# A decoder layer on 8 cores: the residual kept by channel from the output projection on

## The chip, the cores and the metric

The kernel runs on the 8 cores of one Trainium2 chip, all with the same program: core b takes prompt sequence b (2048 tokens) and 16 of the 128 sample sequences (128 tokens), 2176 tokens in all, and nothing is exchanged. The metric is the device time in microseconds of the slowest core.

## The reference, cut to what matters

One layer of width D = 1024, two request groups, then a final RMSNorm:

```
mod = silu(c) @ w_ada + b_ada                     # sh1, sc1, gt1, sh2, sc2, gt2, each per sequence and channel
h = rmsnorm(x, g_norm1) * (1 + sc1) + sh1
... projections, spatial gating, causal convolution, merge of two branches ...
x = x + gt1 * (merged @ w_o)
h = rmsnorm(x, g_norm2) * (1 + sc2) + sh2
gate, up = split(h @ w_ffn_in)                    # D_FF = 2816
x = x + gt2 * ((silu(gate) * up) @ w_ffn_out)
y = rmsnorm(x, g_final)
```

The gates gt1, gt2 and the scales and shifts are one vector of 1024 channels for all prompt tokens of a core, and one for each sample sequence of 8 tokens. Matmuls are in bf16, sums and norms in f32.

## The kernel before, in words

Five engine programs are written out by hand and joined by semaphores: `pe_program` (TensorE), `act_program` (ScalarE), `dve_program` (VectorE), `pool_program` (GpSimd) and `sp_program` (DMA issue). Nothing plans the order: each engine runs its list in order. The 2176 tokens are 17 tiles of 128 (`NTT`), and five blocks (`BLK`: 512, 512, 384, 384, 384; the last holds 256 prompt and the 128 sample tokens). Up to the merge everything is by channel (128 channels on the partitions, tokens along the row): weights are stationary and token blocks move. The merged sum is `SA`, [128, tile, 8, 128].

From the output projection on, the residual is by token. For each tile `pe_program` multiplies with the tile of `SA` stationary and 512 columns of w_o moving, 16 matmuls to a tile (helper `mm`, L376). VectorE multiplies the two PSUM banks by a gate row (`GT1`, all partitions alike) and adds x, tile `X1` (L919, twice 1024 columns). ScalarE squares the tile with a running sum (`n2a`), GpSimd raises the mean to -1/2 (`rsqrt`, L1329, L1331), ScalarE scales the tile into `XNB` (`n2b`), TensorE turns it by blocks of 128 x 128 through the identity (helper `tr`, L373), 136 turns in all, and VectorE and ScalarE put scale and shift on the turned batch (`modulate2`) and write `H2`, by channel again. `N2_AT` says behind which step each batch's halves are turned; the last batches fall into the first FFN units.

The gate rows are made by turning (`gate_row`): the gate is copied to `GX1` or `GX2`, turned eight times and copied to `GT1` or `GT2`, for prompt and sample, once in branch B and once in the FFN.

The FFN runs in two halves of 11 chunks of 128 channels (`NJ`). Each half first makes gate and up for 55 units (chunk, block) of `FFN_IN`, 16 matmuls each into two of the four PSUM pairs, with a silu on ScalarE and a product on VectorE; `H2` moves, the weight panels are stationary. The output projection of the half is by token again: 17 tiles, 22 matmuls of 512 columns each with the activation stationary, then gate row and sum as above. In the second half each tile is followed on ScalarE by a square with sum and a root, and on VectorE by a reciprocal of one column and one pass that scales the tile (`final`, L928 and L922); SP stores the tile.

Weights come as 89 panels through a ring of eight buffers (`WR`), loaded by GpSimd's queue in program order (`load`, `free`), in part before and in part behind its norm work. x is loaded again tile by tile by SP when the buffers come free. Engine helpers record all operations at one line, so groups are told by tile names: `ps` is PSUM, `X` the residual, `xnb` the normed tile, `gx` and `GT` the gate rows.

Of the kernel before, what the change touches and what calls it, by code (L numbers as in the profile page):

```python
# [5 lines left out]
F32 = mybir.dt.float32  # L6
# [16 lines left out]
R_BADA, R_BIN, R_G1, R_LVG, R_LVB, R_BPA, R_LCG, R_LCB, R_BPB, R_G2 = 0, 6, 12, 13, 14, 15, 16, 17, 18, 19  # L23
NVEC = 20
# [12 lines left out]
FFN_IN = [[(0, 0), (0, 1), (0, 2), (0, 3), (1, 0), (1, 1), (1, 2), (1, 3), (0, 4), (1, 4)] +  # L37
# [52 lines left out]
def xslot(tt):  # L90
    return tt + 9 if tt < 8 else tt - 8
# [21 lines left out]
def build():  # L113
# [9 lines left out]
    xc = din("xc", [T, D])  # L123
    ccT = din("ccT", [128, KC, 17])
# [8 lines left out]
    g_final = din("g_final", [1, D])  # L133
# [3 lines left out]
    y_out = dout("y", [T, D])  # L137
# [16 lines left out]
    ident32 = at("ident32", [128, 128], F32, o); o += 512  # L154
# [16 lines left out]
    epsT = at("epsT", [128, 1], F32, o); o += 32  # L171
# [110 lines left out]
    d_xr = [sem(f"d_xr{i}") for i in range(NTT)]  # L282
    d_gfb = sem("d_gfb"); d_y = sem("d_y")
# [1310 lines left out]
```

## Time and profile before

| what | value |
|---|---|
| median of 3 runs | 1207.44 us (1206.99 to 1207.98) |
| profiled execution: span of its slowest core, first to last instruction | 1203.0 us (all cores 1199.2 to 1203.0) |
| own time of that execution | not listed apart; the medians lie 4.4 us above the span |
| mean granted TensorE clock of the cores | 0.988 to 0.991 |
| chain that ended last | PE 84%, DMA 7%, DVE 3%, ACT 3% of the span |

Engines in the rows: PE is TensorE, PEld its weight loads, DVE VectorE, ACT ScalarE, POOL GpSimd. In brackets behind an instruction stands the idle time of its engine just ahead of it and what ended it. The clock is given as a share of the full 2.4 GHz. Times in a timeline are from the start of the span.

### The profile page before, as it was taken

Reading aid. Unit: us, or ns where it says so; the run is one execution under the profiler, and the core shown is the slowest. Engines: PE = TensorE matmul, PEld = TensorE weight load, DVE = VectorE, ACT = ScalarE, POOL = GpSimd, SP = SyncE. Lnnn points to the kernel's source line nnn. Section 1 sums busy time; section 2 is a strip of 40 time slices with the busy share of each in tenths; the row PEclk is TensorE's granted clock in tenths of the full one; section 3 lists DMA queues with packets and bytes.
Section 4 is the critical chain, followed back from the end, with each engine's and each line's share of the span. In section 5 each row is a group of like instructions: output and inputs, shape, how many; then the busy total and the mean of one; then the engine's idle time right before and its main releaser. Section 6 shows DMA issues by size and latency. Waiting matters only on the chain.

```text
span 1203.0 us, 19242 instructions; the slowest of 8 cores (1199.2 to 1203.0 us)
## 1 busy us (share of the span) xinstructions
PE 1132.6 (94%) x6974; PEld 625.6 (52%) x7058; DVE 567.7 (47%) x929; ACT 378.0 (31%) x610; POOL 148.4 (12%) x259
## 2 busy tenths in 40 slices
PE   1689999998999999999999999999999999999997
PEld 0356557554555555555555555555544455555443
DVE  1346456686874444344447652222254322222687
ACT  2344255542332555511126641111100011111222
POOL 3113000232662000011101111000000100000000
PEclk9889999999999999999999999999999999999999
DMA  9974892501521212455664046222200442120133
GB/s 182 231 184 70 175 215 48 136 22 37 96 54 19 36 36 36 111 129 88 98 131 129 1 70 110 35 36 40 36 1 1 63 78 36 31 35 14 72 121 122
DMA packets 43730, 95.25 MB, mean 79 GB/s; under 512 B 21588, under 2 KB 22868, under 8 KB 42968
## 3 DMA queue, kind: packets, MB, share of 16 engines
q0 software_dynamic: 13536, 51.39, 26.3%
q1 hardware_dynamic: 26360, 36.61, 10.1%
q10 hardware_dynamic: 3744, 6.03, 1.4%
q8 instruction: 59, 0.97, 0.3%
q14 instruction: 31, 0.25, 0.1%
HBM read 129.80 MB, written 17.04 MB: 122 GB/s over the span
## 4 chain that ended last, share of the span: by engine, by line
PE 84%; DMA 7%; DVE 3%; ACT 3%; issue 2%; POOL 1%; SPq 0%; DVEq 0%; ACTq 0%; POOLq 0%
PE ps L376 75%; PE ps L501 5%; DMA W<-wp 3%; PE ps L373 3%; DMA x<-xg 2%; ACT sqj L725 1%; DVE ps L919 1%; DMA xg<-stg 1%; DMA xin<-xc 1%; DVE X L919 1%; ACT xnb L725 1%; PE ps L496 0%; POOL rstd L1331 0%; ACT h L725 0%; ACT S L725 0%
## 5 line engine op out<-in xcount | busy, mean ns | idle before, releaser
L376 PE MATMUL ps<-h,W 128*128 128x384 bf16 (+1 forms) x1738 | 325.5, 348 | 5.5 <-DVE X L919 4.4
L376 PE MATMUL ps<-hT,W 128*128 128x384 bf16 (+1 forms) x1571 | 315.8, 349 | 8.1 <-DVE hT L925 3.8
L376 PEld LDWEIGHTS ps<-h,W 128*128 128x128 bf16 x1760 | 172.2, 98 | 155.9 <-issue 7.3
L376 PEld LDWEIGHTS ps<-hT,W 128*128 128x128 bf16 x1600 | 153.9, 98 | 133.7 <-issue 12.7
L919 DVE TENSOR_TENSOR act<-ps,sg 128x384 bf16<-128x384 f32 (+1 forms) x110 | 67.3, 612 | 255.2 <-PE ps L376 251.8
L725 ACT ACTIVATE sg<-ps 128x384 f32<-128x384 f32 (+1 forms) x110 | 58.6, 533 | 350.7 <-PE ps L376 350.6
L376 PE MATMUL ps<-W,act 128*128 128x512 bf16 x732 | 160.6, 379 | 0.8
L1293 POOL DMA_DIRECT2D W<-wp x86 | 46.5, 549 | 683.4 <-PE ps L376 660.5
L376 PEld LDWEIGHTS ps<-W,act 128*128 128x128 bf16 x748 | 73.2, 98 | 88.1
L725 ACT ACTIVATE sgt<-ps,vecT 128x384 bf16<-128x384 f32 (+1 forms) x80 | 49.4, 623 | 158.5 <-PE ps L376 124.4
L919 DVE TENSOR_TENSOR ps<-ps,GT 128x1024 f32<-128x1024 f32 x51 | 62.9, 1233 | 75.6 <-PE ps L376 75.6
L376 PE MATMUL ps<-S,W 128*128 128x384 bf16 (+1 forms) x320 | 65.4, 347 | 2.1 <-ACT S L725 2.1
L922 DVE SCALAR_TENSOR_TENSOR stg<-ps,vecT,sig 128x512 bf16<-128x512 f32 (+3 forms) x48 | 40.8, 864 | 52.8 <-PE ps L376 42.2
L919 DVE TENSOR_TENSOR X<-ps,X 128x1024 f32<-128x1024 f32 x51 | 62.5, 1225 | 6.5 <-DVE ps L919 2.9
L501 PE MATMUL ps<-W,hT 128*128 128x512 bf16 x272 | 64.3, 379 | 1.3 <-issue 1.3
L376 PE MATMUL ps<-nB,W 128*128 128x384 bf16 (+1 forms) x320 | 65.4, 347 | 0.0
L922 DVE SCALAR_TENSOR_TENSOR SA<-ps,vecT,sgt 128x384 bf16<-128x384 f32 (+1 forms) x40 | 26.8, 670 | 72.4 <-PE ps L376 40.2
L376 PE MATMUL ps<-W,SA 128*128 128x512 bf16 x264 | 59.4, 379 | 0.4
L922 DVE SCALAR_TENSOR_TENSOR ps<-ps,vecT,sgt 128x384 f32<-128x384 f32 (+1 forms) x40 | 27.1, 679 | 67.5 <-PE ps L376 67.5
L725 ACT ACTIVATE sqj<-X 128x1024 bf16<-128x1024 f32 x34 | 35.8, 1054 | 71.6 <-DVE X L919 71.5
L373 PE MATMUL ps<-ident,xn 128*128 128x128 f32 x136 | 21.5, 319 | 34.7 <-DVE xn L969 32.6
L725 ACT ACTIVATE tw<-taps,mask 128x384 bf16<-128x384 bf16 x80 | 42.2, 602 | 25.6 <-PE ps L376 25.6
(107 smaller groups left out, 970.1 us busy)
## 6 DMA issues: line engine op xcount, KB each, us to landing
W<-wp POOLq DMA_DIRECT2D x82, 512.0 KB, 8.8
X<-xc SPq DMA_DIRECT2D x17, 512.0 KB, 16.1
y<-X SPq DMA_DIRECT2D x17, 512.0 KB, 2.6
xin<-xc SPq DMA_DIRECT2D x15, 512.0 KB, 8.9
xg<-stg ACTq DMA_DIRECT2D x8, 576.0 KB, 11.4
x<-xg SPq DMA_DIRECT2D x8, 576.0 KB, 10.4
adaw<-wada POOLq DMA_DIRECT2D x4, 1024.0 KB, 25.0
taps<-wp POOLq DMA_DIRECT2D x3, 512.0 KB, 12.5
```

The costliest lines, as they stand in the source:

```text
L373: return e.transpose(out, in_, ident32)
L376: return e.matmul(out, lhsT=lhsT, rhs=rhs, start=k == 0, stop=k == last)
L501: ins = e.matmul(o_, lhsT=hT[:, k, tt * 128:(tt + 1) * 128], rhs=wide(n)[:, k % 4, :], start=False, stop=k == KC - 1)
L725: return e.activation(out=out, in_=in_, func=func, **kw)
L919: return e.tensor_tensor(out=out, in0=in0, in1=in1, op=op)
L922: return e.scalar_tensor_tensor(out=out, in0=in0, scalar=scalar, in1=in1, op0=op0, op1=op1)
L1293: e.dma_start(out=dst, in_=wp[n][:, 0:w]).then_inc(d_w[n % NRING], 16)
```

## The change

The residual is kept by channel, in five block tiles `X1[b]` [128, 8, w]. The output projection and the FFN's output are made with the weights stationary and the tokens moving, 40 units (block, 128 channels) each, into one bank a unit: 8 or 11 matmuls of 512 or 384 columns. The gate is then one number a partition: one pass multiplies and adds x; the sample columns of the last block have two passes of their own, with the gates of the 16 sequences. For the norm, ScalarE squares each unit, GpSimd adds the eight squares of a block, a matmul of all ones in f32 sums over the partitions and leaves the sum in every partition, ScalarE takes the root, VectorE the reciprocal (of a whole width of 512 or 384, in halves) and the product by chunks, ScalarE puts on scale and shift. Gate rows, their turns and the norm's turns go. The order of the first ten FFN units, the weight panels' layout and count (93), the load of x (host-turned `xt`, five DMAs) and the layout of y are changed to suit. The final norm is done the same way behind the second half's output; there the last block's end is split between VectorE and GpSimd.

```diff
-FFN_IN = [[(0, 0), (0, 1), (0, 2), (0, 3), (1, 0), (1, 1), (1, 2), (1, 3), (0, 4), (1, 4)] +
+FFN_IN = [[(j, st) for st in range(NST) for j in range(2)] +
...
+N2_ONES = [9, 17, 25, 33, 40]
+N2_ROOT = [10, 18, 26, 34, 41]
+N2_RECIP = {10: [(0, 0)], 11: [(0, 1)], 18: [(1, 0)], 19: [(1, 1)], 26: [(2, 0)], 27: [(2, 1)], 34: [(3, 0)], 35: [(3, 1)],
+            42: [(4, 0), (4, 1)]}
+N2_CHUNK = {8 * b + 12 + c: [(b, c)] for b in range(4) for c in range(8)}
+N2_CHUNK.update({40: [(3, 4), (3, 5)], 41: [(3, 6), (3, 7)], 42: [], 43: [(4, 0), (4, 1), (4, 2)], 44: [(4, 3), (4, 4), (4, 5)],
+                 45: [(4, 6), (4, 7)]})
...
+        def norm2_sum(b):
...
+            e.wait_ge(p_ac2, ac_after(b, KC - 1))
...
+            mm(bank(4 + b % 2)[:, 0:w], ones32, AC[b % 2][:, 0:w], 0, 0).then_inc(pe_ss2, 1)
...
+        for q in range(NOU):
+            b, d = divmod(q, KC)
...
+            if q >= 4:
+                e.wait_ge(v_x1, q - 3)
+            for k in range(KC):
+                ins = mm(bank(q % 4)[:, 0:w], cols(n)[:, k, (d % 2) * 128:(d % 2 + 1) * 128], SA[:, t:t + nt, k, :], k, KC - 1)
             ins.then_inc(pe_o, 1)
...
+            if q in N2_ONES:
+                norm2_sum(N2_ONES.index(q))
...
+            for r in range(NOU):
+                d, st = out_unit(hb, r)
...
+                if i >= 4:
+                    e.wait_ge(v_fo, i - 3)
...
+                for j in range(NJ):
+                    ins = mm(bank(4 + i % 4)[:, 0:w], down(n)[:, j, :], actb(j)[:, l0:l0 + w], j, NJ - 1)
                 ins.then_inc(pe_fo, 1)
+                if hb == 1 and d == 1 and st >= 1:
+                    e.wait_ge(p_acf, ac_after(st - 1, KC - 1))
...
+                    mm(bank((st - 1) % 2)[:, 0:BLK[st - 1][1]], ones32, FAC[(st - 1) % 2][:, 0:BLK[st - 1][1]], 0, 0).then_inc(pe_ssf, 1)
...
+        def gated(b, d, bk, mi, done):
+
+            x, wp_ = X1[b][:, d, :], BLK[b][1] if b < NST - 1 else 256
+            ins = stt(x[:, 0:wp_], bank(bk)[:, 0:wp_], modc(mi, d), x[:, 0:wp_], ALU.mult, ALU.add)
+            if b == NST - 1:
+                ps = bank(bk)[:, 256:384]
+                n = seq.on(tt_(seqs(ps), seqs(ps), per_seq(mi, d), ALU.mult))
+                e.wait_ge(v_seq, n)
+                ins = tt_(x[:, 256:384], ps, x[:, 256:384], ALU.add)
+            ins.then_inc(done, 1)
...
+        def norm2(step):
+
+            for b, h in N2_RECIP.get(step, ()):
+                e.wait_ge(a_rt2, b + 1)
+                hw = BLK[b][1] // 2
+                rr = RR[b % 2][:, h * hw:(h + 1) * hw]
+                e.reciprocal(out=rr, in_=rr).then_inc(v_r2, 1)
+            for b, c in N2_CHUNK.get(step, ()):
...
+                ins = tt_(XM[i % 3][:, 0:w], X1[b][:, c, :], RR[b % 2][:, 0:w], ALU.mult)
+                ins.then_inc(v_xm, 1)
...
+        def final(b, step):
...
+            if step in (2, 3):
...
+                e.reciprocal(out=rr, in_=rr).then_inc(v_rf, 1)
                 return
...
+            for c in (2 * step - 8, 2 * step - 7):
+                x = X1[b][:, c, :]
+                stt(x, x, vcol(c, R_GF), FRR[b % 2][:, 0:w], ALU.mult, ALU.mult).then_inc(v_y, 1)
...
+        e.wait_ge(a_rtf, NST)
+        for h in range(2):
+            rr = FRR[0][:, 192 * h:192 * h + 192]
+            e.reciprocal(out=rr, in_=rr).then_inc(v_rf, 1)
+        e.wait_ge(a_xg, KC)
+        e.wait_ge(v_rf, 2 * NST)
+        for i in range(2):
+            tt_(X1[NST - 1][:, 4 * i:4 * i + 4, 192:384], XG_[:, 4 * i:4 * i + 4, 192:384],
+                FRR[0][:, 192:384].unsqueeze(1).to_broadcast([128, 4, 192]), ALU.mult).then_inc(v_y, 1)
...
+            e.tensor_tensor(out=ac[b % 2][:, 0:w], in0=first, in1=sq[(base + d) % 4][:, 0:w], op=ALU.add).then_inc(done, 1)
+
+        for b in range(NST):
+            for d in range(1, KC):
+                add_squares(b, d, SQ, AC, a_sq2, p_ac2, pe_ss2)
         for n in range(N_O + NRING, NPANEL):
             free(n)
             load(n)
...
+        for i in range(2):
+            e.tensor_tensor(out=X1[NST - 1][:, 4 * i:4 * i + 4, 0:192], in0=XG_[:, 4 * i:4 * i + 4, 0:192],
+                            in1=FRR[0][:, 0:192].unsqueeze(1).to_broadcast([128, 4, 192]), op=ALU.mult).then_inc(p_y, 1)
...
+            e.dma_start(out=X1[b].rearrange("p k t -> p (k t)"), in_=xt[:, x_col(b):x_col(b) + KC * BLK[b][1]]).then_inc(d_xr[b], 16)
```

On ScalarE the root of step n stands ahead of the square of unit n, and the scale and shift of a chunk behind it; in the FFN steps 40 on are the units p = 0, 1, ...

## Rows read from the trace of the kernel before

**Rows 1.** The page: busy us of each engine, share of the span, instructions.
```profile
PE 1132.6 (94%) x6974; PEld 625.6 (52%) x7058; DVE 567.7 (47%) x929; ACT 378.0 (31%) x610; POOL 148.4 (12%) x259
```

**Rows 2.** Timeline of TensorE, output projection and FFN head (start us, us, instructions).
```profile
610.28 1.46 PE L376 MATMUL ps<-S,W 128*128 128x384 bf16 x8
611.58 1.46 PE L376 MATMUL ps<-hT,W 128*128 128x384 bf16 x8
...
622.20 17.21 PE L376 MATMUL ps<-W,SA 128*128 128x512 bf16 x78
639.28 1.50 PE L373 MATMUL ps<-ident,xnb 128*128 128x128 f32 x12
640.61 3.62 PE L376 MATMUL ps<-W,SA 128*128 128x512 bf16 x15
644.65 1.50 PE L373 MATMUL ps<-ident,xnb 128*128 128x128 f32 x12 [0.43 <-ACT h L725]
...
697.13 3.61 PE L376 MATMUL ps<-h,W 128*128 128x512 bf16 x16 [1.58 <-DVE X L919]
...
733.56 0.55 PE L376 MATMUL ps<-cT,W 128*128 128x17 bf16 x16
```

**Rows 3.** Windows: us, busy PE, PEld, DVE, ACT, POOL, then PEclk: FFN output, tail.
```profile
1113.60:1194.40 80.80, 80.32 (x367) 36.38 (x372) 60.20 (x63) 24.39 (x49) 0.00 (x0) 1.00 0.25 98
1194.40:1203.00 8.60, 0.00 (x0) 0.00 (x0) 5.26 (x6) 1.44 (x3) 0.00 (x0) 0.80 0.45 183
```

**Rows 4.** Timeline of TensorE: the second gate row, and the second half's start.
```profile
546.41 1.06 PE L373 MATMUL ps<-ident,gx 128*128 128x128 f32 x8 [0.71 <-DVE gx L1175]
...
950.00 25.25 PE L376 MATMUL ps<-h,W 128*128 128x512 bf16 x121 [2.82 <-DVE X L919]
```

**Rows 5.** Timeline of the tail, all engines.
```profile
1195.79 1.23 DVE L919 TENSOR_TENSOR X<-ps,X 128x1024 f32<-128x1024 f32 x1
1196.93 0.15 DVE L928 RECIPROCAL rstd<-rstd 128x1 f32<-128x1 f32 x1
...
1199.01 1.28 DVE L922 SCALAR_TENSOR_TENSOR X<-X,rstd,gfb 128x1024 f32<-128x1024 f32 x1
...
y<-X SPq DMA_DIRECT2D x17, 512.0 KB, 2.6
```

**Rows 6.** Groups by line and form: count, busy us, mean ns.
```profile
L725 ACT ACT_TABLE_LOAD x24 | 30.8, 1283 | 16.3 <-DMA vecT<-vecs 7.7 <-PE ps L501 4.6 <-PE ps L376 3.6
...
L1395 POOL TENSOR_TENSOR nB<-ut,ug 128x384 bf16<-128x384 f32 x24 | 21.6, 913 | 11.3 <-DVE ut L922 11.3
...
L1395 POOL TENSOR_TENSOR nB<-ut,ug 128x512 bf16<-128x512 f32 x16 | 18.5, 1158 | 12.2 <-DVE ut L922 9.2 <-ACT ug L725 3.0
...
L922 DVE SCALAR_TENSOR_TENSOR ps<-ps,vecT,sgt 128x384 f32<-128x384 f32 x24 | 15.0, 625 | 33.1 <-PE ps L376 33.1
...
L922 DVE SCALAR_TENSOR_TENSOR ps<-ps,vecT,sgt 128x512 f32<-128x512 f32 x16 | 12.1, 759 | 34.4 <-PE ps L376 34.4
...
L922 DVE SCALAR_TENSOR_TENSOR ut<-ps,vecT,bt 128x128 f32<-128x128 f32 x8 | 2.7, 342 | 0.0
...
L928 DVE RECIPROCAL rstd<-rstd 128x1 f32<-128x1 f32 x17 | 2.6, 154 | 0.3 <-ACT rstd L725 0.3
...
L946 DVE TENSOR_SCALAR negm<-ident 2x1 f32<-2x1 f32 x2 | 0.3, 139 | 0.0
```

**Rows 7.** GpSimd's power of one column beside VectorE: its range, and one place.
```profile
L1331 POOL TENSOR_TENSOR rstd<-var,negh x51: 537/543/1321, 19.0 to 698.7; 128x1 f32<-128x1 f32 x51
...
258.88 1.22 DVE L919 TENSOR_TENSOR cvo<-cvo,lvb 128x1024 f32<-128x1024 f32 x1
...
259.20 1.32 POOL L1331 TENSOR_TENSOR rstd<-var,negh 128x1 f32<-128x1 f32 x1
```

**Rows 8.** The page's DMA issues: KB each, us to landing.
```profile
W<-wp POOLq DMA_DIRECT2D x82, 512.0 KB, 8.8
X<-xc SPq DMA_DIRECT2D x17, 512.0 KB, 16.1
```

More of the change, by code:

```diff
@@ L687, in pe_program @@
                     ins.then_inc(pe_fi, 1)
-                for bi, half in (n2_hooks(NTT + p) if hb == 0 else []):
-                    norm2_half(bi, half)
+                if hb == 0 and NOU + p in N2_ONES:
+                    norm2_sum(N2_ONES.index(NOU + p))
                 if hb == 0 and 10 <= p < 14:
@@ L693, in pe_program @@
                     ada_panel(6, 5, p - 10, cols(n))
[L694 to L711 removed]
+            e.wait_ge(a_fi, (hb + 1) * NFI)
@@ new lines, in modulate2 @@
+        def modulate2(step):
+            for b, c in N2_CHUNK.get(step, ()):
+                l0, w = BLK[b][0], BLK[b][1] if b < NST - 1 else 256
+                i = KC * b + c
+                e.wait_ge(v_xm, i + 1)
+                act(H2[:, c, l0:l0 + w], XM[i % 3][:, 0:w], AF.Identity, bias=modc(M_SH2, c), scale=modc(M_G2, c)).then_inc(a_h2, 1)
+        for q in range(NOU):
+            b, d = divmod(q, KC)
+            w = BLK[b][1]
+            root2(q)
+            e.wait_ge(v_x1, q + 1)
+            if q >= 4:
+                e.wait_ge(p_ac2, ac_after(*divmod(q - 4, KC)))
+            elif q == 0:
+                e.wait_ge(pe_lt, 33)
+            act(SQ[q % 4][:, 0:w], X1[b][:, d, :], AF.Square).then_inc(a_sq2, 1)
+            modulate2(q)
@@ L1246, in dve_program @@
+        e.wait_ge(v_ada, 3)
+        for q in range(NOU):
+            b, d = divmod(q, KC)
+            e.wait_ge(pe_o, q + 1)
+            if d == 0:
+                e.wait_ge(d_xr[b], 16)
+            gated(b, d, q % 4, M_GT1, v_x1)
+            norm2(q)
         for hb in range(2):
@@ L1407, in pool_program, with add_squares @@
             load(n)
-        for tt in range(NTT):
-            e.wait_ge(a_sq2, tt + 1)
-            rsqrt(34 + tt, ssum[:, 17 + tt:18 + tt], 1.0 / D, EPS, ALU.mult, ALU.add, p_rs2)
+        def add_squares(b, d, sq, ac, sqd, done, freed):
+            w, base = BLK[b][1], KC * b
+            e.wait_ge(sqd, base + d + 1)
+            if d == 1:
+                if b >= 2:
+                    e.wait_ge(freed, b - 1)
+                first = sq[base % 4][:, 0:w]
+            else:
+                e.wait_ge(done, ac_after(b, d - 1))
+                first = ac[b % 2][:, 0:w]
+            e.tensor_tensor(out=ac[b % 2][:, 0:w], in0=first, in1=sq[(base + d) % 4][:, 0:w], op=ALU.add).then_inc(done, 1)
+        for b in range(NST):
+            for d in range(1, KC):
+                add_squares(b, d, SQ, AC, a_sq2, p_ac2, pe_ss2)
         for n in range(N_O + NRING, NPANEL):
@@ L1530, in _weights @@
         put(N_V[pair], half(w_in[:, D:2 * D], h, 4 * kh, 4))
-        put(N_O + pair, half(w_o, h, 4 * kh, 4))
+        put(N_O + pair, col(w_o, c0))
     for j in range(FC):
```

424 lines of the change are left out of this document (174 added, 250 removed).

## The prediction

> **What bounds the kernel now.** I began with the page: TensorE is busy for 94% of the span, VectorE for 47%, GpSimd for 12% [rows 1]. So only what leaves TensorE's queue can shorten the time, and only what stops TensorE, or lies behind its last matmul, can lengthen it. TensorE's timeline shows what the output projection and the head of the FFN hold besides bf16 matmuls: ten groups of 12 and two of 8 turns, with idle time around them, 0.43 us ahead of the second group and 1.58 us ahead of the FFN's first matmul [rows 2]. Matmuls of 384 columns run back to back, 8 in 1.30 us, 0.1625 us each [rows 2]; the 374 of 512 columns of the last stage fill its window of 80.8 us, 0.216 us each, at a granted clock of 1.00 [rows 3]. Per column that is the same to about 1%, so turning the products round costs little: 312 matmuls more, at some 2.3 ns over the bare columns, is 0.7 us in all three products together. The tail, from the last matmul's end at 1194.3 to 1203.0, is 8.7 us [rows 3].
>
> **What is removed.** (a) From 622.2 to the end of the FFN's tenth unit, 733.7, are 111.5 us. The work that stays in it is 272 x 0.2156 + 64 x 0.2156 + 96 x 0.1625 = 88.0 us. The rest, 23.5 us, is 136 turns, 12 of them in 1.33 us (639.28 to 640.61), so 0.11 us each and 15.0 us, and waits and re-entries around them [rows 2]. (b) The four gate rows, 8 turns each: 4 x 0.9 us, a wait of 0.7 us ahead of the second, 0.7 us in smaller waits and re-entries, 5.0 us [rows 4]. (c) Between the first half's FFN output and the second half's input TensorE waits 2.8 us for the last tile's gate and sum [rows 4]; output products now use banks 4 to 7 and the input 0 to 3, so this goes. Together 31.3 us.
>
> **What is added, by price.** The next instruction on VectorE starts 0.09 us before the record of the last one ends [rows 5], so occupancy is the mean less 0.09. A gated sum from PSUM is as the product rows of 512 and 384: 0.66 and 0.53 us; of the last block, 256 + 128 + a dependent 128 (0.34 us a piece for 128 columns), 1.15 us. A norm chunk from SBUF, from the 1024-wide row (1.22 us) at the 1.05 ns a column that parts the rows of 512 and 384, is 0.60 and 0.46 us [rows 6, 7]; the last block's, with two sample steps, 1.3 us. GpSimd's sum of 512 or 384 is 1.16 or 0.91 us [rows 6]. Two prices no row shows:
> The **reciprocal** of 256 or 192 columns. The trace has it for one column, 154 ns, where a one-column scalar operation takes 139. From below it is an ordinary pass, 1.05 ns a column (0.33 and 0.26 us). From above, those 15 ns are paid in each column (3.9 and 2.9 us) [rows 6]. Neither row is nearer in width, so I take the middle, 8 ns a column: 2.1 and 1.6 us. The Trainium skill ("VectorE: DVE Perf Modes", the walkthrough of the 8-slice pipeline) says that a reciprocal is an iterative divide with a repeat count of 8. Read as 8 cycles a column it would give an estimate close to the middle; read as a chain with one result a cycle, the lower end and the first rival.
> The **ones-product** in f32. A turn moves 128 f32 columns in 0.11 us [rows 2], so 512 take 0.44; twice that, 0.88, if two f32 operands need double the passes of a copy. I take 0.65: five products over 2176 columns, 2.8 us. The skill's "FP8 and Floating Point Precision" (TensorE Precision Notes) gives four passes for true f32; by that the upper end holds and the sum is 1.6 us longer over both norms.
>
> **The port.** GpSimd's power of one column takes 0.54 us, but 1.32 us when a VectorE sum of two SBUF operands (258.88 to 260.10) is under way, and then ends 0.42 us after it [rows 7]. The chunk products and GpSimd's sums of squares are this pair, and they meet all through the new stage. No row shows VectorE behind GpSimd: from 0 to a whole GpSimd sum of 1.1 us for each. I take it as mutual. The skill ("SBUF — State Buffer", Who interferes with whom) says the pair of ports is locked by whoever starts first, against this change.
>
> **The stage.** Ahead of step 10 VectorE has only gated sums. From there to the FFN's sixth unit it holds 70 us: gated sums 21.5, chunks 27.3, reciprocals 4 x 2.1 + 6 x 1.6 = 18.0, FFN products 3.3. TensorE needs 41.5 + 19.0 + 2.8 = 63.3 us for the same steps. VectorE thus becomes the bound by 6 to 7 us, and it is bunched. Each ones-product stands one unit (1.73 or 1.30 us) behind the last unit of its block and waits for a chain: VectorE's backlog (up to 1.2), gated sum 0.7 (1.15 in the last), hand-over 0.2, square 0.5, GpSimd's sum 1.1, perhaps behind a chunk (0.6), hand-overs 0.2. That is 1.0 us of waiting for block 0, 2.7 for block 1 and 3.2 for each of the others: 13.3. Banks held by late gated sums: 2.5. At the FFN's head VectorE has 18.6 us of work in 19.0 of TensorE's, comes in about 3 us late, and ScalarE loads two more tables (1.28 us each) around the square root, with banks for two units only: 4.5. With the products 2.8: 23.1 us, against 23.5 removed there. (The table loads' price, and the width of the gated sums, are in [rows 6].) What covers the rest: x's blocks 2 to 4 (4.5 MB) are issued when the stage begins and first needed 29 us later (0.5 MB landed in a median of 16.1 us beside others); GpSimd's weight loads come behind its last sum, but the first is needed 30 us later and lands in 8.8; the last output panel, freed by the last input unit, is needed seven units, 16.6 us, later [rows 8].
>
> **The tail.** Within the last FFN output four ones-products cost 2.3 us and wait about 3 us for sums that lock and backlog make late: 5.3. Behind the last matmul: VectorE is 3.3 us late (in block 4 a step is 1.15 + 2 x 0.5 = 2.2 us against 1.79, with a 1.6 us reciprocal in two of them); gated sum 1.2, hand-over 0.2, square 0.5, hand-over 0.2, product 0.5 and 0.25 of latency, root 0.45 and 0.15, half a reciprocal 1.6: 8.35. Then the second half 1.6 and two products of 768 columns (1.7) on VectorE, GpSimd's second one (1.55) behind them: 13.2; store 2.7: 15.9 us (the old tail has the same store behind one scaled pass [rows 5]). Less 8.7, and with the 5.3: 12.5 us.
>
> **Sum.** 23.1 + 12.5 + 0.7 - 31.3 = +5.0 us on the profiled execution's span of 1203.0. Its median over three runs is 1207.4, the 4.4 us around the span staying, so 1212.
>
> **Rivals.** *Reciprocals are an ordinary pass.* For it: every other f32 operation of VectorE costs about 1 ns a column. Against: the 15 ns. VectorE sheds 14.5 us and falls to 55.6 of 63.3; the product waits fall to 5, head and banks to 1.7, so 9.5 in place of 23.1; the tail loses two times 1.3, 2 of backlog and 2 of waits, 6 left. 9.5 + 6 + 0.7 - 31.3 = -15.1: 1192. It decides below some 5 ns a column. This is the case on the other side, with a chance of 0.27. *GpSimd never makes VectorE wait*: [rows 7] show only the reverse. VectorE's backlog shrinks, 2.5 us in the stage and 3 in the tail: 1206.5; 0.13. *GpSimd becomes the bound*: its row adds a bf16 operand, here both are f32; a fifth more on 35 sums in each norm, all on the chain of the product waits, adds 5 us: 1217; 0.10. That nothing is saved on TensorE can't be: the turns leave its queue. Forecast 0.50.
>
> **The numbers.** About 0.2% (2.4 us) is what a measurement here tells from no change: faster ends at 1205.0, slower begins at 1209.9. Faster: all of the first rival, a third of the second, a little of the forecast, 0.34. Within: 0.15. Slower: 0.51. The range must hold the first rival and the third, 1190 to 1219; the forecast's own, by the prices' ends around the middle, is 1206 to 1219.
>
> **What would show it.** A reciprocal of 256 columns near 2.1 us, or near 0.35 (first rival); VectorE over 85% busy from step 10 to the FFN's sixth unit; TensorE idle 2 to 4 us ahead of each ones-product, with GpSimd's sum as what ended it; products of 0.44 to 0.88 us; chunk records longer than 0.69 us where GpSimd adds; the gap of 2.8 us gone; 16 us from the last matmul to the end. The prediction is wrong if TensorE runs through the stage without waits, or if the stage from the projection to the tenth unit is under 100 us.

## The result, and the profile after

After: 1220.82 us median of 4 runs (1219.08 to 1222.07), beside 1207.22 us (1206.69 to 1207.98) for the kernel before on the same chip: a ratio of 1.0106, interval 1.0093 to 1.0120 (the two medians alone give 1.0113). The change makes the kernel 13.6 us slower. The forecast was 1212.0 with a range to 1219: the direction was right, the size was not.

Executions in which one die, or two cores of it, ran at a lower clock and longer are left out of all comparisons, which leaves one execution for experiment 3 and two for experiment 2; the profiles of experiments 2 and 4 hold such a die and are read from the cores that were not disturbed.

To see where the time went I cut the span of every core at the same five events: the first matmul of the output projection, the first product of the condition (`cT`) behind it, the first and the last matmul of the last FFN output, and the end. Medians of the eight cores, in us (the upper of the two in the middle; the medians of the parts do not add up exactly to that of the span):

| part | before | after | difference | forecast |
|---|---|---|---|---|
| up to the output projection | 622.5 | 621.1 | -1.4 | -2.5 |
| projection to the first `cT` product | 111.5 | 121.2 | +9.7 | -0.4 |
| from there to the last FFN output | 378.2 | 373.3 | -4.9 | -5.3 |
| last FFN output | 80.7 | 85.3 | +4.6 | +5.3 |
| tail | 8.8 | 15.3 | +6.5 | +7.2 |
| span | 1202.3 | 1215.9 | +13.6 | +5.0 |

(The forecast's gate rows are split evenly over the first and the third part, as two of the four stand in each; its 0.7 us for more matmuls is in no row. The first part differs by up to 5 us between the cores of one run, so 1 us there means nothing.) Four parts came out within 1.1 us of the forecast, two of them by errors that cancel (below). The whole miss is in the stage from the projection on.

The page's engine line of the kernel after, which answers to [rows 1]:

```profile
PE 1127.0 (92%) x7020; PEld 630.1 (52%) x7092; DVE 566.5 (46%) x1040; ACT 388.7 (32%) x629; POOL 223.8 (18%) x300
```

TensorE is busy 5.6 us less in a span that is 15.8 us longer, so nothing was added to its queue on balance: it waits. VectorE's busy time hardly moved (567.7 us before), GpSimd's rose by 75 us. Where the waits are, the timeline of TensorE shows (core 2, the slowest; start, length, instructions, and in brackets the idle time ahead and what ended it), beside [rows 2]:

```profile
623.64 17.43 PE L354 MATMUL ps<-SA,W 128*128 128x512 bf16 x80
641.19 1.10 PE L354 MATMUL ps<-ac,ones 128*128 128x512 f32 x2
642.12 13.12 PE L354 MATMUL ps<-SA,W 128*128 128x512 bf16 x64
657.19 1.10 PE L354 MATMUL ps<-ac,ones 128*128 128x512 f32 x2 [1.95 <-POOL ac L1422]
658.13 7.96 PE L354 MATMUL ps<-SA,W 128*128 128x384 bf16 x48
666.86 2.76 PE L354 MATMUL ps<-SA,W 128*128 128x384 bf16 x16 [0.77 <-DVE x1b L905]
673.43 1.62 PE L354 MATMUL ps<-ac,ones 128*128 128x384 f32 x2 [3.81 <-POOL ac L1422]
674.85 8.79 PE L354 MATMUL ps<-SA,W 128*128 128x384 bf16 x48
684.03 2.76 PE L354 MATMUL ps<-SA,W 128*128 128x384 bf16 x16 [0.39 <-DVE x1b L905]
690.46 1.62 PE L354 MATMUL ps<-ac,ones 128*128 128x384 f32 x2 [3.67 <-POOL ac L1422]
691.87 8.81 PE L354 MATMUL ps<-SA,W 128*128 128x384 bf16 x48
702.30 3.40 PE L354 MATMUL ps<-h,W 128*128 128x512 bf16 x15 [1.62 <-DVE x1b L902]
708.81 0.88 PE L354 MATMUL ps<-ac,ones 128*128 128x384 f32 x2 [3.11 <-POOL ac L1422]
709.53 7.07 PE L354 MATMUL ps<-h,W 128*128 128x512 bf16 x32
717.39 8.60 PE L354 MATMUL ps<-h,W 128*128 128x512 bf16 x47 [0.79 <-ACT sg L695]
728.17 2.76 PE L354 MATMUL ps<-h,W 128*128 128x384 bf16 x16 [2.19 <-ACT sg L695]
732.89 2.76 PE L354 MATMUL ps<-h,W 128*128 128x384 bf16 x16 [1.95 <-ACT sg L695]
736.34 8.81 PE L354 MATMUL ps<-h,W 128*128 128x384 bf16 x47 [0.70 <-ACT sg L695]
744.99 0.55 PE L354 MATMUL ps<-cT,W 128*128 128x17 bf16 x16
```

Three things are to be read here. **The waits**: 1.95, 3.81, 3.67 and 3.11 us ahead of the ones-products, each ended by GpSimd's last sum, and seven smaller ones; 20.95 us in all. **The products**: a pair of 512 columns takes 0.93 us up to the next matmul, one of 384 columns 0.72 us at 708.81, but 1.42 and 1.41 us behind the two longest waits. **The count**: between 702.30 and the first `cT` product there are 15 + 32 + 47 + 16 + 16 + 47 = 173 matmul records. Ten units of 16 would be 160; it is eleven units, 176, with three records missing.

The same stretch by windows (length, busy time of PE, PEld, DVE, ACT and POOL, then the granted clock), cut where the products end:

```profile
642.10:658.10 16.00, 14.05 (x67) 6.57 (x66) 13.98 (x16) 10.05 (x15) 9.15 (x7) 1.00 0.23 83
658.10:674.80 16.70, 12.12 (x67) 6.75 (x66) 15.22 (x20) 10.96 (x19) 7.24 (x7) 0.95 0.01 2
674.80:691.90 17.10, 13.04 (x68) 7.09 (x67) 13.41 (x23) 10.50 (x19) 8.57 (x8) 0.90 0.00 0
691.90:702.30 10.40, 8.79 (x49) 5.02 (x49) 7.70 (x14) 3.25 (x6) 2.31 (x3) 0.92 0.01 2
702.30:709.50 7.20, 4.09 (x17) 1.75 (x17) 4.89 (x13) 5.68 (x9) 4.92 (x6) 1.00 0.00 0
```

VectorE is busy for 87%, 91%, 78% and 74% of the first four windows, and the granted clock is 0.90 to 0.95 in three of them. The product of 384 columns that takes 1.42 instead of 0.72 us ran at the lower of the two levels, 1.2 GHz, and the 48 matmuls behind it take 8.8 us, where the same 48 take 7.96 us at 658.13. So behind each of the two long waits 0.7 us are lost in the product and 0.84 us in the matmuls: 3.1 us. By the clock of the windows (0.05 x 16.7 + 0.10 x 17.1 + 0.08 x 10.4) it is 3.4 us, of which some 0.3 us lie in the waits themselves.

The other cores show that this is not a plain addition. All eight lose 3.4 us of clock in the stage (what is missing in the granted clock, summed over it), but not all at the same place: five nearly as core 2, while on core 3 the products behind waits of 3.82 and 3.48 us take 0.72 us, and it is the 64 matmuls behind the product that waited 1.95 us that take 12.29 us (10.56 us at full clock, in experiment 3). There the later waits are shorter, 19.2 us in all, and the stage is 120.0 us long, against 121.4 us on core 2. So a part of what the clock takes is time that TensorE would otherwise have waited. Experiment 2 bears this out: its cores 1, 4 and 5 lose no clock in the stage and need 110.3 to 110.4 us, cores 6 and 7 lose 1.7 us and need the same, and core 0 loses 3.4 us and needs 111.7 us. The 3.1 us are what TensorE spent at the lower level, not what would be won without it.

Groups by line and form in the window 605 to 770, which holds the stage (count, busy us, mean ns, and the engine's idle time ahead), for the prices of [rows 6]:

```profile
L902 DVE TENSOR_TENSOR xm<-x1b,rr 128x512 f32<-128x512 f32 x16 | 17.0, 1060 | 0.0
L902 DVE TENSOR_TENSOR xm<-x1b,rr 128x384 f32<-128x384 f32 x24 | 15.4, 647 | 0.0
L1211 DVE RECIPROCAL rr<-rr 128x192 f32<-128x192 f32 x6 | 7.9, 1334 | 0.0
L1211 DVE RECIPROCAL rr<-rr 128x256 f32<-128x256 f32 x4 | 7.0, 1748 | 0.5 <-ACT rr L695 0.5
L1422 POOL TENSOR_TENSOR ac<-ac,sq 128x512 f32<-128x512 f32 x12 | 15.5, 1292 | 7.9 <-ACT sq L695 7.8
L1422 POOL TENSOR_TENSOR ac<-ac,sq 128x384 f32<-128x384 f32 x18 | 19.1, 1062 | 24.1 <-ACT sq L695 23.5
L695 ACT ACT_TABLE_LOAD x4 | 5.1, 1283 | 0.1
```

And one place of the timeline of VectorE and GpSimd, ahead of the product at 657.19, with one chunk outside it:

```profile
653.80 1.27 POOL L1422 TENSOR_TENSOR ac<-ac,sq 128x512 f32<-128x512 f32 x1 [0.51 <-ACT sq L695]
...
654.42 1.20 DVE L902 TENSOR_TENSOR xm<-x1b,rr 128x512 f32<-128x512 f32 x1
...
655.78 1.26 POOL L1422 TENSOR_TENSOR ac<-ac,sq 128x512 f32<-128x512 f32 x1 [0.71 <-ACT sq L695]
656.07 1.52 DVE L902 TENSOR_TENSOR xm<-x1b,rr 128x512 f32<-128x512 f32 x1
...
658.04 0.67 DVE L902 TENSOR_TENSOR xm<-x1b,rr 128x512 f32<-128x512 f32 x1
```

A chunk product that starts inside a GpSimd sum ends 0.55 us behind it, in 1.20 and 1.52 us; alone it takes 0.67. [Rows 7] had shown GpSimd held back by VectorE; this is VectorE held back by GpSimd. The Trainium skill ("SBUF — State Buffer", Who interferes with whom) has the two share a pair of ports that is locked by whoever starts first. The trace agrees: each of the two slow chunk products starts inside a sum and ends 0.55 us behind it.

The tail (all engines, behind the last bf16 matmul at 1203.6), beside [rows 5]:

```profile
1206.55 0.88 PE L354 MATMUL ps<-fac,ones 128*128 128x384 f32 x2 [2.84 <-POOL fac L1422]
...
1207.27 0.86 PE L354 MATMUL ps<-fsq,ones 128*128 128x384 f32 x2
1208.29 0.58 ACT L695 ACTIVATE frr<-ps,epsT 128x384 f32<-128x384 f32 x1 [0.67 <-PE ps L354]
1208.97 2.56 DVE L1280 RECIPROCAL frr<-frr 128x192 f32<-128x192 f32 x2 [1.48 <-ACT frr L695]
1210.53 4.27 POOL L1436 TENSOR_TENSOR x1b<-xgl,frr 128x768 f32<-128x768 f32 x2 [4.23 <-DVE frr L1280]
1211.64 3.98 DVE L902 TENSOR_TENSOR x1b<-xgl,frr 128x768 f32<-128x768 f32 x2
```

The two reciprocals and the last products, two on each engine at once, fill 6.65 us of the 15.2.

### The profile page after: what moved, and what is told of

The parts are those of the page before. It is cut to its first block, busy times and chain, and to the rows that moved or that the text cites. A ratio compares the mean times of both kernels' runs of the same rounds, so it can differ in the third digit from the quotient of the medians.

```text
span 1218.8 us, 19750 instructions; the slowest of 8 cores (1214.8 to 1218.8 us)
## 1 busy us (share of the span) xinstructions
PE 1127.0 (92%) x7020; PEld 630.1 (52%) x7092; DVE 566.5 (46%) x1040; ACT 388.7 (32%) x629; POOL 223.8 (18%) x300
## 4 chain that ended last, share of the span: by engine, by line
PE 81%; DMA 7%; DVE 4%; issue 3%; ACT 2%; POOL 1%; SPq 0%; DVEq 0%; ACTq 0%; POOLq 0%
PE ps L354 74%; PE ps L479 5%; DMA W<-wp 3%; PE ps L351 2%; DMA x<-xg 2%; DVE xm L902 1%; DVE x1b L905 1%; DMA xg<-stg 1%; DMA xin<-xc 1%; ACT L695 1%; POOL ac L1422 1%; ACT h L695 1%; PE ps L474 0%; DVE x1b L902 0%; ACT S L695 0%
## 5 line engine op out<-in xcount | busy, mean ns | idle before, releaser
L1296 POOL DMA_DIRECT2D W<-wp x90 | 49.2, 553 | 708.0 <-PE ps L354 685.1
L354 PE MATMUL ps<-act,W 128*128 128x384 bf16 (+1 forms) x868 | 161.8, 347 | 0.7
L354 PEld LDWEIGHTS ps<-act,W 128*128 128x128 bf16 x880 | 86.0, 98 | 77.1 <-issue 2.0
L905 DVE SCALAR_TENSOR_TENSOR x1b<-ps,modT,x1b 128x512 f32<-128x512 f32 (+2 forms) x120 | 76.3, 636 | 97.1 <-PE ps L354 96.7
L354 PE MATMUL ps<-nB,W 128*128 128x384 bf16 (+1 forms) x320 | 65.4, 347 | 0.0
L354 PE MATMUL ps<-SA,W 128*128 128x384 bf16 (+1 forms) x320 | 61.6, 354 | 1.2 <-DVE x1b L905 1.2
L354 PEld LDWEIGHTS ps<-SA,W 128*128 128x128 bf16 x320 | 31.9, 100 | 32.3 <-issue 6.3
L354 PEld LDWEIGHTS ps<-S,W 128*128 128x128 bf16 x320 | 31.3, 98 | 29.8 <-issue 2.5
## 6 DMA issues: line engine op xcount, KB each, us to landing
xg<-stg ACTq DMA_DIRECT2D x8, 576.0 KB, 12.9
x<-xg SPq DMA_DIRECT2D x8, 576.0 KB, 10.1
x1b<-xt SPq DMA_DIRECT2D x3, 1536.0 KB, 18.5
x1b<-xt SPq DMA_DIRECT2D x2, 2048.0 KB, 20.3
```

The source lines that it names most:

```text
L354: return e.matmul(out, lhsT=lhsT, rhs=rhs, start=k == 0, stop=k == last)
L905: return e.scalar_tensor_tensor(out=out, in0=in0, scalar=scalar, in1=in1, op0=op0, op1=op1)
L1296: e.dma_start(out=dst, in_=wp[n][:, 0:w]).then_inc(d_w[n % NRING], 16)
```

## The experiments

All ratios are to the kernel before, on the same chip. The kernel after has 1.0106. Edits are against the kernel after unless said otherwise.

**1. Reciprocals of one column.** It measures the whole weight of the reciprocals, and so the first rival. The other columns of the factor stay the root, so the result is wrong. The two reciprocals of the tail are edited in the same way.

```
-                e.reciprocal(out=rr, in_=rr).then_inc(v_r2, 1)
+                e.reciprocal(out=rr[:, 0:1], in_=rr[:, 0:1]).then_inc(v_r2, 1)
...
-                e.reciprocal(out=rr, in_=rr).then_inc(v_rf, 1)
+                e.reciprocal(out=rr[:, 0:1], in_=rr[:, 0:1]).then_inc(v_rf, 1)
```

> The changed kernel, but each reciprocal of both norms works on one column only (the other columns of the factor stay the root, so h2 and y are scaled wrongly). The changed kernel stood at 1220.8 us; its reciprocals of 256 and 192 columns take 1.75 and 1.33 us, 15 us in the stage from the output projection to the FFN's tenth unit (121.4 us long) and about 15 us behind it. Theory A (VectorE's own work bounds the stage, reciprocals above all): the stage falls by 11 to 14 us, waits ahead of the ones-products fall under 1.5 us, the granted clock stays at 1.00, the tail behind the last matmul falls from 15.2 by 2.6 us; total near 1203. Theory B (the port shared with GpSimd bounds it): chunk records stay near 1.06 us, the stage falls by 5 us or less, total near 1213. Theory C (the chain square, GpSimd sum, ones-product bounds it by its length alone): the waits of 2 to 3.8 us stay, total 1216 or more.

0.9953 (0.9935 to 0.9971): by the ratios 18.5 us less than the kernel after, and faster than the one before. Stage 105.7, last output 84.7, tail 13.0. TensorE's waits of the stage fall from 20.95 to 8.87 us, and the clock stays at 1.00 on all cores; 12.1 us and the 3.1 us at the lower level make 15.2 us, nearly the stage's whole gain of 15.5 us, which is more than the 11 to 14 us expected. The waits ahead of the products fell to at most 1.85 us (2.00 on one core), where under 1.5 us were expected. What stands in the kernel's own rows (groups, and a product of TensorE's timeline) is that the chunk products are as slow as ever:

```profile
L902 DVE TENSOR_TENSOR xm<-x1b,rr 128x512 f32<-128x512 f32 x16 | 16.5, 1030 | 0.0
```

```profile
668.75 0.88 PE L354 MATMUL ps<-ac,ones 128*128 128x384 f32 x2 [1.85 <-POOL ac L1422]
```

So the lock is still paid in full, but with 15 us less on VectorE it is mostly hidden.

**2. GpSimd's sums of one column.** All sums but the last of each block, so that GpSimd hardly holds the port and is not late; the sums of squares, and with them the result, are wrong.

```
+            n = w if d == KC - 1 or (done is p_acf and b == NST - 1 and d == KC - 2) else 1
-            e.tensor_tensor(out=ac[b % 2][:, 0:w], in0=first, in1=sq[(base + d) % 4][:, 0:w], op=ALU.add).then_inc(done, 1)
+            e.tensor_tensor(out=ac[b % 2][:, 0:n], in0=(first if n == 1 else sq[(base + d) % 4])[:, 0:n], in1=sq[(base + d) % 4][:, 0:n], op=ALU.add).then_inc(done, 1)
```

> The changed kernel, but GpSimd's sums of squares work on one column, except the one that feeds the ones-product, which adds the last square to itself (so both norms divide by a wrong root). The port is then nearly free and GpSimd is never late; the last sum of a block is still full length. Theory B (port): chunk records of 512 columns fall from 1.06 to 0.69 us, worth 6 us of VectorE's time in the stage, and 3 to 4 us in the last output: total 1209 to 1212. Theory A (reciprocals): 1214 to 1217, the waits ahead of the ones-products fall by about 1 us each. Theory C (GpSimd's chain): as B, but with the waits gone altogether, total near 1205.

Two executions, 1208.95 and 1209.27 us, beside a mean of 1205.8 us for the kernel before: 1.003, within the 1209 to 1212 us expected if the port is the cause. (The ratio on record, 1.0077 with an interval of 1.0008 to 1.0145, also takes in a third execution, of 1226.81 us.) Stage 110.4: 10.8 us less than after. The chunk of 512 columns takes 720 ns, that of 384 559. The waits ahead of the products do not vanish, 1.13 to 2.57 us (core 5), as they would if GpSimd's chain alone held TensorE.

**3. The factor in PSUM.** The root and the reciprocal stay in the bank of the ones-product, so that a chunk product has one SBUF operand and one in PSUM. Nothing is left out; this takes the lock away and leaves every sum as it was. As the factor now occupies the bank, the ones-product two blocks on waits for the chunk products and not for the root. In the final norm the factor of the last block stays in SBUF.

```
-                act(RR[b % 2][:, 0:w], bank(4 + b % 2)[:, 0:w], AF.Sqrt, bias=epsT[:, 0:1], scale=1.0 / D).then_inc(a_rt2, 1)
+                act(bank(4 + b % 2)[:, 0:w], bank(4 + b % 2)[:, 0:w], AF.Sqrt, bias=epsT[:, 0:1], scale=1.0 / D).then_inc(a_rt2, 1)
...
-                ins = tt_(XM[i % 3][:, 0:w], X1[b][:, c, :], RR[b % 2][:, 0:w], ALU.mult)
+                ins = tt_(XM[i % 3][:, 0:w], X1[b][:, c, :], bank(4 + b % 2)[:, 0:w], ALU.mult)
```

> The changed kernel, with the norm's factor kept in the PSUM bank of the ones-product: root and reciprocal work there in place, and the chunk products (and the final scaling passes of blocks 0 to 3) read one SBUF and one PSUM operand. Nothing is left out. Theory B (the port, by which a two-SBUF-operand pass waits for GpSimd's sums and they for it): chunk records of 512 columns go from 1.06 to 0.70 us whether or not GpSimd adds, GpSimd's sums from 1.29 to 1.27 us, the stage falls by 5 to 7 us, total near 1211. If the slow chunks have another cause, records and total stay (1220).

One execution, 1207.96 us. Stage 111.5: 9.7 us less than after, where 5 to 7 us were expected; its cores lose 1.7 us of clock in the stage, where those of the kernel after lose 3.4 us, so the clock is a part of this. The groups show the price of the lock beside the sum's own duration:

```profile
L900 DVE TENSOR_TENSOR xm<-x1b,ps 128x512 f32<-128x512 f32 x16 | 10.8, 678 | 0.0
...
L1420 POOL TENSOR_TENSOR ac<-ac,sq 128x512 f32<-128x512 f32 x12 | 15.3, 1272 | 7.3 <-ACT sq L695 6.6 <-POOL ac L1420 0.4
```

1060 ns become 678 (and 647 become 545), while GpSimd's sum takes 1272 instead of 1292 (and 999 instead of 1062): VectorE paid for most of the sharing, (1060 - 678) x 16 + (647 - 545) x 24 = 8.6 us of it in the stage, GpSimd for 20 x 12 + 63 x 18 ns = 1.4 us. Experiments 2 and 3 agree within 1.1 us of stage, so GpSimd's share of the loss is the lock, and not that it is busy.

**4. Both 1 and 2.**

```
+            n = w if d == KC - 1 or (done is p_acf and b == NST - 1 and d == KC - 2) else 1
...
-                e.reciprocal(out=rr, in_=rr).then_inc(v_r2, 1)
+                e.reciprocal(out=rr[:, 0:1], in_=rr[:, 0:1]).then_inc(v_r2, 1)
```

> Both cuts together: reciprocals and GpSimd's sums of one column (the last sum of a block full length). If A and B are the whole cause, TensorE runs through the stage with waits under 1 us, at a granted clock of 1.00, and the stage is about 88 (its bf16 work) + 4 (ones-products) + 5 (table loads and hand-overs at the FFN's head) = 97 us in place of 121.4; the last output and tail lose 4.4 + 3 us: total 1189 to 1193. If something else costs (the table loads around the root, weights, x by blocks), the stage stays over 102 us and the total over 1197.

0.9915 (0.9891 to 0.9939). Stage 101.9. Alone, the edits give 15.5 and 10.8 us of stage, together 19.3: the two causes overlap, since both count only as far as they make VectorE late. The stage of 97 us and the total of 1189 to 1193 us that were expected were missed (1195.5 us). The expectation took over the 88 us of bf16 work from the prediction; it is 91.5 us (below). With products of 4.0 us and waits of 4.8 us (core 5: 1.13, 0.61, 0.40, 1.95, 0.69) that makes 100.3 us of the 101.9.

**5. ln and exp on ScalarE, factor in PSUM.** The factor as exp(-0.5 ln(mean + eps)), so that VectorE has no reciprocal at all. Nothing is left out.

```
-                act(RR[b % 2][:, 0:w], bank(4 + b % 2)[:, 0:w], AF.Sqrt, bias=epsT[:, 0:1], scale=1.0 / D).then_inc(a_rt2, 1)
+                m = seq.on(act(bank(4 + b % 2)[:, 0:w], bank(4 + b % 2)[:, 0:w], AF.Ln, bias=epsT[:, 0:1], scale=1.0 / D))
+                e.wait_ge(a_seq, m)
+                act(bank(4 + b % 2)[:, 0:w], bank(4 + b % 2)[:, 0:w], AF.Exp, scale=-0.5).then_inc(a_rt2, 1)
```

> The changed kernel with both causes taken away and nothing left out: the factor is made by ScalarE as exp(-0.5 ln(mean + eps)) in place of root and reciprocal, and lies in PSUM (that of the very last block in SBUF). Theory (reciprocals and port are the cause): the stage falls from 121.2 to 102 to 104 us, the last output to 84, the tail to about 13.5: total 11 to 13 us below the kernel before, as with both cuts (0.9915). Rival: the two functions lie in different ScalarE tables, each factor then costs two or more loads of 1.28 us in the chain of the final norm and between squares; stage 108 or more, total 5 us below before or less.

0.9919 (0.9899 to 0.9939), 1196.1 us beside 1205.6 us: 9.5 us less, where 11 to 13 were expected. Stage 102.6, tail 13.4, both as expected. Two groups of it:

```profile
L695 ACT ACT_TABLE_LOAD x4 | 5.1, 1283 | 0.1
...
L695 ACT ACTIVATE ps<-ps 128x512 f32<-128x512 f32 x2 | 1.2, 582 | 0.2
```

In the place of two reciprocals of 1748 ns stands one exp of 582 ns on an engine with room. The window has four table loads and the whole kernel 27, as before the edit.

**6. ln and exp, factor in SBUF.** As 5, without the move to PSUM.

```
+                m = seq.on(act(RR[b % 2][:, 0:w], bank(4 + b % 2)[:, 0:w], AF.Ln, bias=epsT[:, 0:1], scale=1.0 / D))
+                e.wait_ge(a_seq, m)
+                act(RR[b % 2][:, 0:w], RR[b % 2][:, 0:w], AF.Exp, scale=-0.5).then_inc(a_rt2, 1)
```

> Only the reciprocals go from VectorE (ln and exp on ScalarE), the factor stays in SBUF, so the port is as in the changed kernel. Nothing is left out. If the table loads cost nothing much: the stage as with reciprocals of one column, 105.7 us, total 5 to 6 us below the kernel before; chunk records of 512 columns stay near 1.03 us. If tables are reloaded for each factor: stage 108 to 112.

0.9966 (0.9952 to 0.9980), stage 106.3, chunk products of 512 columns in 975 ns: the reciprocals alone are 14.9 us of stage, the lock 3.7 us more once they are gone.

**7. The ones-products a unit later.** On top of 5.

```
-N2_ONES = [9, 17, 25, 33, 40]
-N2_ROOT = [10, 18, 26, 34, 41]
+N2_ONES = [10, 18, 26, 34, 41]
+N2_ROOT = [11, 19, 27, 35, 42]
```

> As the kernel with ln and exp and the factor in PSUM, but each ones-product of the second norm and the step that makes the factor stand one unit later in TensorE's and ScalarE's order. If what is left of the stage's excess is TensorE waiting in order for the chain of square and sum (about 1 us a block), it is 2 to 4 us shorter than that kernel; if the waits only move to the FFN's head, where the last blocks' h2 is needed, it is the same within 1 us.

0.9903 (0.9883 to 0.9922), stage 99.5, again 0.9898 (0.9883 to 0.9913) on another chip. The second product and the longest wait that is left, in TensorE's timeline:

```profile
655.60 1.02 PE L354 MATMUL ps<-ac,ones 128*128 128x512 f32 x2
...
710.65 2.76 PE L354 MATMUL ps<-h,W 128*128 128x384 bf16 x16 [1.95 <-ACT sg L695]
```

No product waits any more; three waits at the FFN's head, 3.5 us, are left. The products, with no gap ahead of them, take 0.86 and 0.64 us, 3.7 us in all. With 91.5 us of bf16 work that makes 98.7 of the 99.5 us, so the stage is accounted for.

The wait of 1.95 us stands at this place in every kernel from after to 9. By the trace it comes from the order of the program: ScalarE has three scale-and-shifts of the last block ahead of the silu that frees the bank, and VectorE makes the chunks for them one in 1.26 us (a product of 0.54 us and two sample steps of 0.29 us, with hand-overs), 3.8 us for three against 2.6 us of matmuls in a unit. No run changed this order.

**8. Squares summed by TensorE.** On top of 5: squares in bf16, each summed by a ones-product of its own, 40 of them, and no GpSimd in this norm.

```
-            mm(bank(4 + b % 2)[:, 0:w], ones32, AC[b % 2][:, 0:w], 0, 0).then_inc(pe_ss2, 1)
+            mm(bank(4 + b % 3)[:, 0:w], onesb, SQ[q % 4][:, 0:w], d, KC - 1).then_inc(pe_ss2, 1)
```

> As the kernel with ln and exp and the factor in PSUM, but in the second norm the squares are stored in bf16 and summed by TensorE itself, 40 bf16 ones-matmuls two units behind their square, in place of GpSimd's 35 sums and five f32 products; nothing is left out. TensorE has 40 x 0.18 = 7.2 us more against 4.0 us of f32 products. Theory C2 (GpSimd's part of the chain still holds TensorE): its waits go, the stage is 99 to 101 us. Rival: only work is added, the stage is 3 us longer than with GpSimd's sums, 105 to 107.

0.9935 (0.9920 to 0.9950), stage 103.3, 0.7 us more than in 5 and between what the two theories expected. The 40 products take 16 x 0.216 + 24 x 0.1625 = 7.4 us of TensorE against 4.0 us for five in f32, so GpSimd's chain had cost 2.7 us there, 1.6 of them in TensorE's listed waits (5.35 us against 3.76). GpSimd is thus not the bound of the stage once the reciprocals are gone; with them in place, experiments 2 and 3 say the same.

**9. The last scaling on VectorE alone.** On top of 7, with 7 itself run again beside it.

```
-        for i in range(2):
-            tt_(X1[NST - 1][:, 4 * i:4 * i + 4, 192:384], XG_[:, 4 * i:4 * i + 4, 192:384],
-                FRR[0][:, 192:384].unsqueeze(1).to_broadcast([128, 4, 192]), ALU.mult).then_inc(v_y, 1)
+        for i in range(4):
+            tt_(X1[NST - 1][:, 2 * i:2 * i + 2, :], XG_[:, 2 * i:2 * i + 2, :],
+                FRR[0][:, 0:384].unsqueeze(1).to_broadcast([128, 2, 384]), ALU.mult).then_inc(v_y, 1)
```

> The kernel with the factor by ln and exp, kept in PSUM, and the ones-products a unit later, with one more edit: the last block's multiplication by the factor is 4 VectorE products of 768 columns instead of 2 on VectorE and 2 on GpSimd at once. Nothing is left out. Theory (the two engines make each other wait there, as GpSimd's pair ends some 5.1 us after it starts in the run before, while one such VectorE product alone took 0.86 us): 4 x 0.86 = 3.4 us, so the last store begins over a microsecond earlier, the tail goes from 13.4 us to about 12, and the ratio to the kernel before from 0.990 to 0.989. Rival (the sharing costs nothing, since the pair of stores on two queues is what ends last): tail 13.4 us and the same time as its neighbour in this call.

> The kernel that the last-scaling kernel differs from by one edit, again, on the same chip and with the same runs of the kernel before: ratio 0.990 and tail 13.4 us by both theories. It is the base that the other is read against.

0.9885 (0.9868 to 0.9901), 1191.27 us, beside 1193.03 us (0.9898) without the edit. The tail falls from 13.3 to 12.1 us, the other parts behind the start of the projection are the same to 0.1 us. The last products, shared:

```profile
1183.92 3.43 DVE L904 TENSOR_TENSOR x1b<-xgl,frr 128x768 f32<-128x768 f32 x2 [2.33 <-ACT frr L695]
1183.95 5.06 POOL L1425 TENSOR_TENSOR x1b<-xgl,frr 128x768 f32<-128x768 f32 x2 [3.58 <-ACT frr L695]
```

and on VectorE alone:

```profile
1183.31 3.56 DVE L904 TENSOR_TENSOR x1b<-xgl,frr 128x768 f32<-128x768 f32 x4 [2.17 <-ACT frr L695]
```

Four products on one engine end 1.5 us earlier after their start than four on two engines. GpSimd would not have been the faster one without the lock either: from its 1.27 and 1.00 us for 512 and 384 columns, two products of 768 columns are, as an estimate, 3.6 us. This is the fastest kernel of the study: 14.5 us under the kernel before on the same chip, and with the whole of the change in it. Its two medians are 1.8 us apart, of which the tail explains 1.2; the rest lies in the first part, which differs by more than that between cores.

Side by side (medians of the cores, us; the tails of 2 and 3 lie at 15.3 on some cores and at 16.3 to 16.8 on the others, so between after, 2 and 3 the tail tells nothing):

| kernel | stage | last output | tail | ratio |
|---|---|---|---|---|
| after | 121.2 | 85.3 | 15.3 | 1.0106 |
| 1 reciprocals of one column | 105.7 | 84.7 | 13.0 | 0.9953 |
| 2 sums of one column | 110.4 | 84.3 | 16.3 | 1.003 (two runs) |
| 3 factor in PSUM | 111.5 | 84.2 | 16.6 | one run |
| 4 both 1 and 2 | 101.9 | 83.9 | 12.9 | 0.9915 |
| 5 ln and exp, in PSUM | 102.6 | 83.9 | 13.4 | 0.9919 |
| 6 ln and exp, in SBUF | 106.3 | 84.7 | 14.0 | 0.9966 |
| 7 as 5, products later | 99.5 | 83.9 | 13.4 | 0.9903 |
| 8 as 5, sums on TensorE | 103.3 | 83.9 | 13.6 | 0.9935 |
| 9 as 7, last scaling | 99.5 | 83.9 | 12.1 | 0.9885 |

## Why the prediction was wrong in size and right in kind

**The step that failed first: what is removed, (a).** It took the stage to end with the FFN's tenth unit and put the work that stays at 88.0 us. The stretch that it measured, up to the first `cT` product at 733.56, holds eleven units, the fifth of 512 columns among them, as the kernel before shows behind [rows 2]'s unit at 697.13:

```profile
702.10 3.40 PE L376 MATMUL ps<-h,W 128*128 128x512 bf16 x15
...
706.21 2.76 PE L376 MATMUL ps<-h,W 128*128 128x384 bf16 x16
...
710.20 23.52 PE L376 MATMUL ps<-h,W 128*128 128x384 bf16 x126
```

Three single units and eight more (126 records of 128; three of 512 columns and five of 384, 10.3 + 13.0 us) are eleven. The work that stays is 272 x 0.2156 + 80 x 0.2156 + 96 x 0.1625 = 91.5 us. So only 20.0 us of the 111.5 were turns and waits, not 23.5. The trace says so as well: 136 turns are 15.0, the six listed waits of this stretch 4.0 (0.43, 0.48, 0.70, 0.48, 1.58, 0.32) and the re-entries about 1, which leaves 91.5; the prediction did not add them up against its 23.5. With this alone the sum would have been +8.5 and the time 1215.9.

**A term that was missing: the clock.** The sum has no term for it. On core 2 two waits of 3.8 and 3.7 us were each followed by a product and matmuls at the lower level: 3.1 us (less, if counted by what a fast clock would have won, as above). The prediction had such waits (3.2 us each) and did not ask what comes behind them.

**The ones-products** measured 0.93 us (512 columns) and 0.72 us (384) at full clock, 4.0 us for the five, where 0.65 and 2.8 us were taken: the upper end held. The Trainium skill's four passes for true f32 ("FP8 and Floating Point Precision", TensorE Precision Notes) agree: 0.93 us is 4.3 of the 0.2156 us of a bf16 matmul of that width, and the 0.86 us of experiment 7 are 4.0. (The prediction put the upper end at 1.6 us more over both norms; its own prices, 4352 columns at 0.23 us for 512, give 1.95.)

Together, as an inventory of core 2: 3.5 (count) + 3.1 (clock) + 1.2 (products) + 0.7 (waits, below) = 8.5 of the 10.1 us by which the stage was missed. The rest, 1.6 us, is in fills and hand-overs of some tenths around the products (17.55 us where 80 matmuls are 17.25, for one), which the forecast had not priced.

**The waits** were forecast at 20.3 us and measured 20.95: ahead of products 13.3 against 12.5 (0, 1.95, 3.81, 3.67, 3.11), banks 2.5 against 1.2 (0.77, 0.39), FFN head 4.5 against 7.3 (1.62, 0.79, 2.19, 1.95, 0.70). That the total fits is luck: behind it stand two prices that erred in opposite ways. The reciprocals took 1.75 and 1.33 us, not 2.1 and 1.6 (15.0 us in the stage instead of 18.0). The lock, counted as backlog of a chunk or so, made the chunk products 1060 ns long instead of 690. The forecast of VectorE busy for over 85% from step 10 to the sixth unit missed: it is 76% (65.4 us of 86.1, windows 642.1 to 728.2), above 85% only in the first two windows; when TensorE waits, VectorE in its turn runs out of gated sums.

**VectorE becomes the bound, through reciprocals and the port**: shown. Taking the reciprocals away gives 15.5 us of stage (experiment 1), taking the lock away 9.7 (3), both 18.6 (5), each with what the clock then no longer takes.

**The last output** grew by 4.6 us, 5.3 forecast, split otherwise: products 3.2 us (2.3 forecast), a wait of 1.0 us (3 forecast). **The tail**: 15.3 against 15.9. The end of the first reciprocal came 6.7 us behind the last bf16 matmul instead of 8.35, and the second one took 1.28 us instead of 1.6. Against this the last products took 4.1 us instead of 1.7 + 1.55, as those of VectorE (4.0 us) run beside GpSimd's and the forecast gave them no lock, and the store 3.2 instead of 2.7. The errors nearly cancel, which is luck again. **The hand-over** of 2.8 us and the gate rows went: the third part shrank by 4.9 us, 5.3 forecast. **The 312 matmuls more** are 180 by the kernel's own lists (48 in the projection, 66 in each output), so 0.4 us and not 0.7.

**The rivals.** The first, reciprocals as an ordinary pass, is false as to the chip (6.2 ns a column, above the 5 ns that were to decide), and its price was nearly right: 20 us between forecast and rival, 18.5 us between the kernel after and experiment 1 (by its own prices VectorE sheds 15.1 us and not 14.5). The second, GpSimd never makes VectorE wait, is refuted by the chunk records, and its price of 5.5 us was too low: the lock's removal gave 9.7 us in the stage and 12.9 us between the median after and the one execution (their kernels before differ by 1.1 us). The third had the sums a fifth dearer. Alone they took 1.27 and 1.00 us, 9 to 10% more than [rows 6], they end the waits of the products, and yet GpSimd is not the bound: with the same sums and no reciprocals the waits fall by more than half, with the reciprocals and hardly any sums the stage is only 1.1 us shorter than with full sums and no lock (2 against 3), and without reciprocals and sums the kernel is no faster (8).

The range ended at 1219, 1.8 us short of the median. It took in the ends of the prices, but neither a mistake in the inventory of the stage nor anything that a wait does to the clock behind it.

## What to carry to other kernels

Before a stage's "removed" is used, add up what stays, what goes and the waits, and see that they give the stage's length to a few tenths; count units by the records between the two events that bound the stage. When work moves off a saturated TensorE, ask for each engine that inherits it how late it will be at the point where TensorE needs it; here an element-wise reciprocal of a row that is the same for all partitions cost 15 us of the stage, and ln and exp on ScalarE, the factor left in PSUM, one unit more of slack and one engine instead of two for the last products turned a loss of 1.1% into a gain of 1.2%. Two engines that share a port were slower together than one alone (5.06 us against 3.56), so splitting a short last step between them is to be measured, not assumed.

## What the runs showed of the hardware that was not expected

- VectorE's reciprocal costs 6.2 ns a column: 155 ns for one, 1334 for 192, 1748 for 256.
- A chunk product with two SBUF operands that meets a GpSimd sum waits until the sum is done (1.20 and 1.52 us instead of 0.67), and GpSimd loses little (1292 against 1272 ns, 1062 against 999); with one operand in PSUM the chunk product takes 678 ns beside the same sums.
- On core 2 the clock fell to its lower level at waits of 3.81 and 3.67 us (a product of 384 columns in 1.42 us instead of 0.72), not at one of 3.11 us (0.72). On core 3 of the same execution the products behind 3.82 and 3.48 us took 0.72 us, and the fall came in the matmuls behind the product that had waited 1.95 us. In experiment 3 the product behind a wait of 2.73 us had a record of 1.15 us instead of 0.88. So the length of the wait alone does not decide; what does stays open.
- An f32 matmul with f32 weights shows as two instructions, 0.93 us for 512 columns, 0.86 us where no gap stands ahead of it.
- Ln and exp took the place of the square root with no table load more (4 of 1283 ns in the window, 27 in the kernel, with either).
